# Branch products of a hybrid decoder layer written as three products of high and low parts

## The edit

ScalarE copies each branch weight (128x512) and, for each branch, its activations into a high part; GpSimd subtracts to make the low parts; TensorE runs `three` on them. The high weights (two buffers) and both parts of the activations lie in the room of `H`, so `x` is loaded into `H` a second time after the last branch product, and the residual waits for that. The semaphores of the layer norm steps are folded into one, counted in order.

```diff
+        branch_words = alias("branch_parts", "residual", 0, TT * D, F32R)
+        BWH = [branch_words[:, i * 512:(i + 1) * 512].rearrange("p (j n) -> p j n", j=2) for i in range(2)]
+        BXH, BXL = (branch_words[:, i * 512:(i + 1) * 512].rearrange("p (j t) -> p j t", j=2) for i in (2, 3))
+        branch_low = alias("branch_lo", "expert_slots", mixer_area + NRAW * RAWW, NRAW * BRW, F32R)
+        BWL = [branch_low[:, i * BRW:(i + 1) * BRW].rearrange("p (j n) -> p j n", j=2) for i in range(NRAW)]
...
             sp.wait_ge(s.branch_ps, NGATE)
+            for t in range(TT):
+                sp.dma_start(H[:, t, :], x_v[:, t, :]).then_inc(x_tile_in[t], 16)
...
+            for g in range(NGATE):
+                wb = BRAW[g % NRAW].rearrange("p (j n) -> p j n", j=2)
+                pool.wait_ge(s.branch_w_hi, g + 1)
+                nc.gpsimd.tensor_tensor(BWL[g % NRAW], wb, f32(BWH[g % 2]), ALU.subtract).then_inc(s.branch_w_lo, 1)
+                if g % 4 == 0:
+                    y = YT[BRANCHES[g // 4]]
+                    pool.wait_ge(s.branch_x_hi, g // 4 + 1)
+                    nc.gpsimd.tensor_tensor(BXL, y, f32(BXH), ALU.subtract).then_inc(s.branch_x_lo, 1)
...
+            def branch_x_hi(i):
+
+                b = BRANCHES[i]
+                if i:
+                    act.wait_ge(s.branch_ps, 4 * i)
+                else:
+                    act.wait_ge(s.xscaled, TT)
+                if b == 2:
+                    act.wait_ge(s.ln_step, 8)
+                else:
+                    act.wait_ge(s.attn_ready, {3: 2, 1: 4, 0: 6}[b])
+                nc.scalar.activation(BXH, YT[b], ACT.Copy).then_inc(s.branch_x_hi, 1)
+
+            def branch_w_hi(g):
+
+                if g >= 2:
+                    act.wait_ge(s.branch_ps, g - 1)
+                else:
+                    act.wait_ge(s.xscaled, TT)
+                act.wait_ge(branch_in[g % NRAW], 16 * (g // NRAW + 1))
+                nc.scalar.activation(BWH[g % 2], BRAW[g % NRAW].rearrange("p (j n) -> p j n", j=2), ACT.Copy)\
+                    .then_inc(s.branch_w_hi, 1)
...
                 if (n - FIRST_SCORES) % 2 == 0 and 0 <= p < len(PAIRS):
                     exp_pair(p)
+                if NIN <= n < NIN + NGATE and (n - NIN) % 4 == 0:
+                    branch_x_hi((n - NIN) // 4)
+                if NIN <= n + 1 < NIN + NGATE:
+                    branch_w_hi(n + 1 - NIN)
...
                 dve.wait_ge(s.tile_done, t + 1)
+                dve.wait_ge(x_tile_in[t], 32)
...
-                b = BRANCHES[g // 4]
-                if g % 4 == 0:
-                    if b == 2:
-                        pe.wait_ge(s.yc_ready, 1)
-                    else:
-                        pe.wait_ge(s.attn_ready, {3: 2, 1: 4, 0: 6}[b])
+                pe.wait_ge(s.branch_x_lo, g // 4 + 1)
                 if g:
                     pe.wait_ge(s.tmp_mul, g)
-                pe.wait_ge(branch_in[g % NRAW], 16 * (g // NRAW + 1))
-                wb = BRAW[g % NRAW].rearrange("p (j n) -> p j n", j=2)
+                pe.wait_ge(s.branch_w_lo, g + 1)
                 for m in range(2):
+                    c = slice(m * 128, (m + 1) * 128)
                     for j in range(2):
-                        ins = mm(BRB[:, m * T:(m + 1) * T], wb[:, j, m * 128:(m + 1) * 128], YT[b][:, j, :],
-                                 start=(j == 0), stop=(j == 1))
+                        ins = three(BRB[:, m * T:(m + 1) * T], BWH[g % 2][:, j, c], BWL[g % NRAW][:, j, c], BXH[:, j, :], BXL[:, j, :],
+                                    j == 0, j == 1)
                 ins.then_inc(s.branch_ps, 1)
```

More of the change, by code:

```diff
@@ L148, in trunk_kernel @@
             w_hi w_lo part_done proj_evac branch_ps
-            conv_t conv_u conv_acc conv_out ln_sum ln_cent ln_sq ln_var ln_root ln_z ln_t yc_ready
+            conv_t conv_u conv_acc conv_out ln_step
             cq_sq cq_sum cq_root cq_ready
@@ L154, in trunk_kernel @@
             score_ps conv_a_sb logit_ready row_max neg_max prob_exp prob_ready pt_ps pt_sb pv_ps attn_ready
-            gate_t merged tmp_mul merge_hi merge_split
+            branch_w_hi branch_w_lo branch_x_hi branch_x_lo gate_t merged tmp_mul merge_hi merge_split
             tile_done h_ready wr_ready h_sq h_root h_rstd hs_hi hs_split hst_ps hst_sb_act hst_sb_dve logits_ps router_exp
@@ L780, in _ @@
                 if n == LN_AT + 1:
-                    act.wait_ge(s.ln_cent, 1)
-                    nc.scalar.activation(LNT, flat(CACC), ACT.Square).then_inc(s.ln_sq, 1)
+                    act.wait_ge(s.ln_step, 2)
+                    nc.scalar.activation(LNT, flat(CACC), ACT.Square).then_inc(s.ln_step, 1)
                 if n == LN_AT + 2:
[L784 to L787, removed]
+                    act.wait_ge(s.ln_step, 4)
+                    root(LNV, MISC[:, 0:T], 256).then_inc(s.ln_step, 1)
+                    act.wait_ge(s.ln_step, 6)
+                    nc.scalar.activation(LNT, flat(CACC), ACT.Tanh).then_inc(s.ln_step, 1)
             merged_hi(KD - 2)
@@ L991, in merge @@
                     if g + NIN > LN_AT + 1:
-                        dve.wait_ge(s.yc_ready, 1)
+                        dve.wait_ge(s.ln_step, 8)
                     V.scalar_tensor_tensor(TMPA, TMPB, 1.0, BRB[:, :], ALU.add, ALU.mult).then_inc(s.tmp_mul, 1)
@@ L1101, in _ @@
                 if n == LN_AT + 1:
-                    dve.wait_ge(s.ln_sum, 1)
+                    dve.wait_ge(s.ln_step, 1)
                     V.scalar_tensor_tensor(CACC, MISC[:, 0:T].unsqueeze(1).to_broadcast([P, 2, T]), -1.0 / 256, CACC,
-                                           ALU.mult, ALU.add).then_inc(s.ln_cent, 1)
+                                           ALU.mult, ALU.add).then_inc(s.ln_step, 1)
                 if n - 2 - NIN >= NGATE - 4:
@@ L1108, in _ @@
                 if n == LN_AT + 2:
-                    dve.wait_ge(s.ln_root, 1)
+                    dve.wait_ge(s.ln_step, 5)
                     link(V.reciprocal(LNV, LNV))
@@ L1113, in _ @@
                         ins = V.tensor_scalar(CACC[:, j, :], CACC[:, j, :], HPAR[:, j:j + 1], HPAR[:, 2 + j:3 + j], ALU.mult, ALU.add)
-                    ins.then_inc(s.ln_z, 1)
-                    dve.wait_ge(s.ln_t, 1)
+                    ins.then_inc(s.ln_step, 1)
+                    dve.wait_ge(s.ln_step, 7)
                     V.scalar_tensor_tensor(YT[2].rearrange("p j t -> p (j t)"), LNT, 1.0, CACC.rearrange("p j t -> p (j t)"),
-                                           ALU.add, ALU.mult).then_inc(s.yc_ready, 1)
+                                           ALU.add, ALU.mult).then_inc(s.ln_step, 1)
             merged_lo(KD - 2)
@@ L1696, in _ @@
                     pe.wait_ge(s.conv_out, 2)
-                    channel_sum(MISC[:, 0:T], [CACC[:, j, :] for j in range(2)], s.ln_sum)
+                    channel_sum(MISC[:, 0:T], [CACC[:, j, :] for j in range(2)], s.ln_step)
                 if n == LN_AT + 2:
-                    pe.wait_ge(s.ln_sq, 1)
-                    channel_sum(MISC[:, 0:T], halves(LNT), s.ln_var)
+                    pe.wait_ge(s.ln_step, 3)
+                    channel_sum(MISC[:, 0:T], halves(LNT), s.ln_step)
                 if n == 2:
```

## What the kernel has to compute

```python
merged = jnp.zeros_like(xn)
for i, y in enumerate((y_a, y_b, y_c, y_d)):          # y: (256 tokens, 256)
    gate = jax.nn.sigmoid(xn @ w_gate[i] + b_gate[i])  # w_gate[i]: (1024, 1024)
    merged = merged + gate * (y @ w_branch[i])         # w_branch[i]: (256, 1024)
h = h + merged @ w_out                                 # the residual; h was x
```

## Where the time went without the edit

| what | value |
| --- | --- |
| time, median of 3 runs | 477.9 us (476.91 to 480.86) |
| the profiled execution: time, span of its records | 477.12 us, 475.2 us |
| granted TensorE clock, mean | 0.983 |
| busy: TensorE, VectorE, ScalarE, GpSimd | 445.3, 251.0, 174.4, 2.3 us |
| 100 to 140 us: TensorE, VectorE, ScalarE busy; clock | 40.00, 31.47, 20.01 us of 40; 1.00 |
| 180 to 220 us: TensorE, VectorE, ScalarE busy; clock | 40.00, 24.95, 20.52 us of 40; 1.00 |
| data moved in the slices from 214 to 237 us | 101 and 47 GB/s |
| data moved from 300 to 318 us; share of the DMA engines | 420 GB/s; 1.01 |
| branch products (line 1746): records, mean of one, sum of busy | 128, 379 ns, 30.3 us |
| GpSimd fill of 128x1024 float32 | 952 ns |
| VectorE subtraction of 128x1024 for the low part (line 909), mean | 1170 ns |

### One profiled run, no edit

One profiled execution on the slowest core, in us unless ns is written; L12 is line 12 of the kernel. 1 busy time (PEld: TensorE's weight loads), 2 busy tenths in 40 slices (PEclk: granted clock), 3 DMA queues, 4 the chain that ended last, 5 costly groups with the idle time before them and its releaser, 6 DMA issues.

```text
span 475.2 us, 7553 instructions
## 1 busy us (share of the span) xinstructions
PE 445.3 (94%) x2959; PEld 318.3 (67%) x2959; DVE 251.0 (53%) x527; ACT 174.4 (37%) x328; POOL 2.3 (0%) x12
## 2 busy tenths in 40 slices
PE   8999999999999999999999899999998999958692
PEld 6998999889999899998876254463443544614221
DVE  3759758778788557565466451512445415212013
ACT  6653556534634427254382122130230121301004
POOL 1000000000000000000000000000000000000000
PEclk9999999999999999999999999999998999989897
DMA  8992565886844548943199699999999999999982
GB/s 275 276 288 91 177 192 205 291 299 216 284 134 144 173 147 273 322 161 101 47 419 424 252 421 422 403 418 394 424 422 420 425 418 421 421 423 419 417 332 92
DMA packets 55527, 141.15 MB, mean 297 GB/s; under 512 B 8539, under 2 KB 40514, under 8 KB 43714
## 3 DMA queue, kind: packets, MB, share of 16 engines
q1 hardware_dynamic: 55202, 140.57, 78.6%
q10 hardware_dynamic: 288, 0.07, 0.1%
HBM read 139.58 MB, written 1.05 MB: 296 GB/s over the span
## 4 chain that ended last, share of the span: by engine, by line
PE 76%; DMA 8%; DVE 8%; SPq 4%; issue 2%; ACT 1%; DVEq 0%; ACTq 0%
PE bank L1884 15%; PE bank L1524 9%; PE bank L1526 8%; PE bank L1525 8%; PE bank L1924 8%; PE bank L1746 6%; DMA expert_slots<-in_w_exp_up 5%; DMA expert_slots<-in_w_in 3%; PE bank L1825 2%; PE bank L1501 2%; PE bank L1826 2%; PE bank L1960 2%; PE bank L1760 2%; PE bank L1762 2%; PE bank L1961 2%
## 5 line engine op out<-in xcount | busy, mean ns | idle before, releaser
L1524 PE MATMUL bank<-act_hi,w_parts 128*128 128x256 f32 x384 | 111.6, 291 | 0.7 <-DVE w_parts L909 0.5
L1526 PE MATMUL bank<-act_lo,w_parts 128*128 128x256 f32 x384 | 107.9, 281 | 0.0
L1525 PE MATMUL bank<-act_hi,w_parts 128*128 128x256 f32 x384 | 107.8, 281 | 0.0
L1884 PE MATMUL bank<-expert_slots,merged_t 128*64 128x512 f32 (+1 forms) x304 | 81.4, 616 | 9.0 <-DMA part_words<-in_w_exp_up 4.8
L909 DVE TENSOR_TENSOR w_parts<-expert_slots,w_parts 128x1024 fp32r<-128x1024 f32 (+4 forms) x63 | 72.0, 1170 | 19.1 <-ACT w_parts L660 19.0
L1524 PEld LDWEIGHTS bank<-act_hi,w_parts 128*128 128x128 f32 x384 | 72.7, 189 | 3.2 <-issue 1.6
L1525 PEld LDWEIGHTS bank<-act_hi,w_parts 128*128 128x128 f32 x384 | 72.4, 189 | 0.3
L1526 PEld LDWEIGHTS bank<-act_lo,w_parts 128*128 128x128 f32 x384 | 72.4, 189 | 0.0
L660 ACT ACTIVATE w_parts<-expert_slots 128x1024 fp32r<-128x1024 f32 (+4 forms) x63 | 62.0, 1021 | 26.3 <-issue 13.7
L1884 PE MATMUL bank<-scratch,merged_t 128*32 128x512 f32 (+1 forms) x112 | 52.4, 623 | 0.0
L1884 PEld LDWEIGHTS bank<-expert_slots,merged_t 128*64 128x64 f32 (+1 forms) x304 | 23.6, 127 | 39.8 <-issue 39.3
(11 more groups left out here) (288 smaller groups left out, 632.8 us busy)
## 6 DMA issues: line engine op xcount, KB each, us to landing
expert_slots<-in_w_exp_down SPq DMA_DIRECT2D x22, 1024.0 KB, 20.4
expert_slots<-in_w_exp_gate SPq DMA_DIRECT2D x18, 1024.0 KB, 10.8
expert_slots<-in_w_exp_up SPq DMA_DIRECT2D x18, 1024.0 KB, 12.8
expert_slots<-in_w_gate SPq DMA_DIRECT2D x16, 1024.0 KB, 5.7
expert_slots<-in_w_in SPq DMA_DIRECT2D x7, 1024.0 KB, 5.8
scratch<-in_w_exp_gate SPq DMA_DIRECT2D x7, 1024.0 KB, 22.6
scratch<-in_w_exp_up SPq DMA_DIRECT2D x7, 1024.0 KB, 24.7
part_words<-in_w_exp_gate SPq DMA_DIRECT2D x6, 1024.0 KB, 20.4
```

Source lines behind the costliest of these rows:

```text
L1524: mm(dst, wh, xh, start=first, stop=False)
L1525: mm(dst, wl, xh, start=False, stop=False)
L1526: return mm(dst, wh, xl, start=False, stop=last)
L1884: ins = mm(HIDDEN[at:at + width, :], x, wide(LOAD_OF[position, 0] % RING // 2, k), start=(k == 0), stop=(k == KD - 1), skip_group_check=True)
```

## Timing with the edit

Change in run time: -1.0%.

The changed kernel takes 471.86 us (median of 14 runs, 470.66 to 476.27) against 478.07 us before (14 runs, 475.34 to 480.86). The ratio is 0.9898 with a 95% interval from 0.987 to 0.9925, which is 3.6 to 6.2 us less; the two medians lie 6.2 us apart. The profiled execution took 471.2 us, with a span of 469.4 us. TensorE's busy time falls from 445.3 to 439.7 us; VectorE's rises from 251.0 to 269.7, ScalarE's from 174.4 to 184.7 and GpSimd's from 2.3 to 37.6 us.

A forecast was written before the change was run, and what follows sets the result against it. The prediction took TensorE to bound the gate units: 477.9 us, less 5.1 us for sixteen shorter branch products, plus 0.5 us of waiting, gives 473.3 us, range 470.3 to 477.3 us.

The forecast's parts named there:

- the branch product: In each of sixteen gate units on TensorE: twelve products, 1.41 us, replace 1.73 us; 0.32 us less each, 5.1 us in all.
- the second load of x: Before the residual: 1 MB, falling where only 47 to 101 GB/s move, with some 20 us until the residual.
- cross-check of the 1.73 us: Branch product in the gate units: unit distance 7.40 us less 48 products of 0.117 us was said to give the same.
- The waits in the first two branches: Activations of the first two branches are tight; copy and subtraction need 1.6 to 2.1 us, so 0.5 us waiting in all.
- the prediction's two likeliest cases: Whole kernel: faster by over 1%, chance 0.48, and within 1%, chance 0.43.
- The added work: ScalarE's 20 copies, about half of 1.05 us each, and GpSimd's 20 subtractions, 1 to 1.5 us each, fit inside a unit.
- The rival: GpSimd's subtractions slow VectorE; low parts and attention over 1 us late in sixteen units, about 483 us; slower by over 1%: 0.09.
- The way to the end: Expert stage: its loads wait for buffers that come free earlier by the same amount, so the gain should pass to the end.

## Review

### Why the prediction was nearly right

**The main cause.** The prediction took TensorE as the bound of the gate units and counted the branch product: 1.73 us as four float32 products, 1.41 us as twelve, 0.32 us less in each of sixteen units, 5.1 us in all. That is the cause. With TensorE's products alone put back, and every copy, subtraction, wait and the second load of x kept, the residual begins at 240.78 us, against 240.74 in the kernel before and 236.44 with the change, and the kernel takes 479.88 us (ratio to the kernel before 1.0000 to 1.0064). From ScalarE's first tanh of a gate to the residual it is 147.88 us before, 148.21 us with the products put back and 143.51 us with the change: the shorter products save 4.70 us, and the waits take back 0.33 us (the change's first tanh comes 0.07 us later). The size was slightly off: the twelve products took 1.44 us, because they follow each other every 0.120 us where the gate's do so every 0.117 us, and so the distance of two plain units fell by 0.29 us, from 7.40 to 7.11 us. (The prediction's cross-check of the 1.73 us, 7.40 us less 48 times 0.117, gives 1.78 and not the same; nothing else rests on it.)

The Trainium skill, FP8 and Floating Point Precision, section "TensorE Precision Notes", has true float32 as four passes through the array. If every pass took the same time, twelve products for sixteen passes would be an estimated 0.75 of the time, by that page; the trace has 1.44 for 1.73 us, 0.83, and decides.

**The waits in the first two branches.** The prediction allowed 0.5 us in all for the units in which a branch begins whose activations come late, because ScalarE's exponentials end just before the gate's products do and a copy and a subtraction follow them. Measured: 0.2 us in the first and 0.2 us in the fifth gate unit, where TensorE begins 0.05 us after GpSimd ends the activations' low part. The sum to the residual, fourteen times 0.29 us and twice 0.11 us, is 4.3 us, and the two traces have 4.30 us, against 4.6 us forecast: the gain was put 0.5 us too high and the waits 0.1 us, which partly cancel. The predicted 473.3 us missed the measured 471.86 us by 1.4 us, within the spread of the runs (470.66 to 476.27 us). By the ratio the whole gain is 4.9 us, by the medians 6.2 us; what it has beyond 4.3 us arises behind the residual and is not explained, so the good agreement of 4.9 with 4.6 us is in part luck. At 1.0% less the result lies on the border of the prediction's two likeliest cases, faster by over 1% and within 1%.

**The added work.** ScalarE's copies took 0.62 us, where the prediction had half of 1.05 us. GpSimd's subtraction of 128x512 was put at 1 to 1.5 us; ten of the 20 took 1.29 to 1.44 us, nine 1.82 to 2.28 us and one 3.22 us. Half of them were thus longer than estimated, but both stayed within a unit, as forecast.

**The rival.** The prediction named GpSimd slowing VectorE as the strongest way to a slower kernel, with a loss of over 1 us in each of sixteen units, 483 us in all. (That sum does not come out: sixteen times 1 us on top of 473.3 us is 489 us.) The slowing is real, the loss was not: from 83 to 160 us, the stretch of the scoring units (the first eight gate units, in which attention is interleaved), VectorE's busy time went from 62.87 to 72.98 of 77 us, which fits into the 14 us that it had idle there and leaves 4 us. How near that is to the edge the other runs show. With 16 more subtractions on GpSimd the kernel took 481.39 us, slower than the one before. With two thirds of the branch products left out (only high by high), it took 466.59 us, and the scoring units did not get shorter at all: 68.5 against 68.2 us from the first to the ninth gate unit. There TensorE came to the fifth unit's branch product before VectorE's delayed row maxima had let the low part be made; it waited 2.8 us, and its granted clock was 0.50 for the 4 us after. With GpSimd's subtractions left out as well, that stretch took 62.6 us and the kernel 461.01 us. So the change took a gain on TensorE by spending nearly all of VectorE's spare time, and after it TensorE, which waits for almost nothing there, and VectorE's chain meet within 0.2 us in the fifth unit: a faster TensorE alone gains nothing over that stretch.

**The way to the end.** The gain was forecast to pass through the expert stage, as its loads wait for buffers that come free earlier. In the two profiled executions they did: the last expert weights landed 4.1 us earlier, after 4.30 us at the residual. It is not proved beyond them, as the stretch from the residual to the end took 233.0 to 238.0 us in the six profiled executions. The second load of x, 1 MB, was issued at 214.02 us, with the residual at 236.44 us, and cost nothing up to there: with the products alone put back the load stayed, and from the last tanh to the residual that kernel took 24.15 us, the kernel before 24.14 us.

### What to carry to other kernels

Where one engine is busy without a gap, count its instructions at the distance at which they start, not at their own durations, and multiply by the number of times; here that gave 4.6 us, waits included, for the 4.30 us measured up to the residual. Work that goes to an idle engine is not free when that engine slows another: look at the neighbour's mean durations by shape and at its idle time in that stretch, since a change can be a gain and at the same time use up the room for the next one. When a wait names an engine, follow it back to the first of the chain that was busy, not idle, and look at the granted clock behind it, since the loss can be twice the wait.

### What the runs showed of the hardware

GpSimd's subtractions stretched some of VectorE's instructions and left others alone. Scalings from SBUF to SBUF went from 284 to 806 ns, and back to 283 ns without GpSimd's work. GpSimd's own subtractions, all of one shape, took unequal times: ten of the 20 took 1.29 to 1.44 us, nine 1.82 to 2.28 us and one 3.22 us, beside VectorE's two subtractions for the weights, which took 2.35 us as in the kernel before (after the change, from 113.76 us):

```profile
113.76 2.35 DVE L952 TENSOR_TENSOR w_parts<-expert_slots,w_parts 128x1024 fp32r<-128x1024 f32 x2
114.04 3.22 POOL L638 TENSOR_TENSOR branch_lo<-expert_slots,branch_parts 128x512 fp32r<-128x512 f32 x1 [3.52 <-ACT branch_parts L757]
```

There GpSimd, which began second, was the one that was held up; it ends 1.15 us after VectorE's pair. Who loses is thus not fixed. The Trainium skill, SBUF — State Buffer, section "Who interferes with whom", says "Issue order, not op shape, decides who blocks". The first subtraction of VectorE's pair agrees, which began 0.28 us before GpSimd's; the second began at about 114.9 us, 0.8 us after GpSimd's, and was not held up, so these rows bear the sentence out only in part.

A wait of TensorE was followed by a lower clock. With only the high parts multiplied, TensorE was busy 1.22 of the 4 us from 124 to 128 us, and its granted clock was 0.50, the level of 1.2 GHz, from 128 to 132 us, though it was busy throughout; from 134 us on it was 1.00. The two units around it took 5.7 us more than without GpSimd's subtractions, for a wait of 2.8 us.

Products of the same shape and type started every 0.120 us from the tiles of the branches and every 0.117 us from those of the gates; no run tells why.
